# Starting the V stage for one token tile among the gate batches of the other, with second-key one-hots on ScalarE

## The chip, the cores and the metric

The kernel runs on one core of a Trainium2 chip. The metric is device time in microseconds. The profile is of one execution; its times count from the span's start.

## The reference, cut to what matters

The program is two transformer blocks for 512 tokens of width 1024, in float32. The change touches only the last part, a feed-forward layer with 16384 experts (`peer_ffn`). Every token picks 16 experts in each of 8 heads: an expert's number is 128 times its first key plus its second key, both from 0 to 127.

```python
sub_scores = einsum('bshpk,hpnk->bshpn', q, subkeys)
top_v, top_i = top_k(sub_scores, 16)                    # 16 best first keys, 16 best second keys
cand   = top_v[..., 0, :, None] + top_v[..., 1, None, :]
best_v, best_pos = top_k(cand.reshape(..., 256), 16)
expert = take(128 * first_key + second_key, best_pos)
gates  = softmax(best_v)
ub  = u[expert]                                         # rows of 1024, one per token and expert
hid = gelu(einsum('tkd,td->tk', ub, x)) * gates
out = einsum('tk,tkd->td', hid, v[expert])
```

The result is scaled, added to the residual, normalised and written.

## The kernel before, in words

The 512 tokens are four tiles of 128. Tiles 0 and 1 are "gathered": for each of 128 slots (8 heads by 16 experts) an indirect DMA brings one row of `u`, later one of `v`, for each token into a buffer of 128 x 1024 f32. There are 32 blocks of 16 such rows (`BLOCKS`), 512 rows in all, in a ring of 9 buffers. POOL issues the gathers (L1279), each after the row 9 places earlier is used. VectorE uses a row by a dot product (`u`, L2583) or by adding it, weighted, to a sum (`v`, L2597). Some `v` rows are used on TensorE instead, by a matmul with a diagonal matrix of weights (`PE_ROWS`, `row_half`, L1912).

Tiles 2 and 3 are "dense": their 256 tokens are multiplied with all experts. First 128 tiles of `u` are streamed (`u` stage, L1893), giving `hg[:, n, :]` for first key n. Then a gate matrix is multiplied into `hg`, and then 128 tiles of `v` (512 KB each, 4 buffers, issued by SP in order) are streamed through TensorE (V stage, L1928). For each tile of `v` TensorE makes four products: two token tiles by two halves of 512 columns, summed in PSUM banks 0 to 3.

The gates come in 64 batches of 4 tokens; batches 0 to 31 are tile 2, batches 32 to 63 tile 3. For a batch b:

- second-key one-hots for 4 tokens, 128 x 512: VectorE compares an iota with PSUM bank 3 (L2615)
- first-key one-hots times gate, 128 x 128 for each token: token 0 by VectorE (L2619), tokens 1 and 2 by ScalarE (a Square, L1084, then a Relu, L1088), token 3 by POOL (L1287)
- four 128 x 128 matmuls on TensorE (`gate_batch`, L1882), which count up `mix_mm`
- VectorE multiplies the result into `hg` (`mix`, L2626), which counts up `mixed`

The one-hots of batches from 20 on have two buffers, so each engine waits before batch b until `mix_mm` says that batch b-2 is through (POOL has four buffers and waits for b-4). The matmuls of batch b wait for `mixed` of batch b-3.

Batches 0 to 19 run beside the end of the `u` stage. Batches 20 to 63 run in a stretch of their own, `gate_matrices` on VectorE, a loop on each other engine; below it is called the gate stretch. In it VectorE takes no row. TensorE takes the 16 rows of `PE_HOLE` (rows 238 to 253), half a row behind most batches, with diagonals from ScalarE (4) and VectorE (12), and POOL issues 14 gathers (`HOLE_NEXT`), one after the batch's one-hot column. The V stage begins when all 64 batches are mixed:

```python
pe.wait_ge(s("mixed"), ND // 4)
for n in range(NKEYS):
    ...
    for i in range(2):
        for half in range(2):
            ins = pe.matmul(ps[:, 2 * i + half, :], hg[:, n, P * i:P * i + P], stream[j][:, 4 * half:4 * half + 4, :],
```

After the gate stretch VectorE takes rows 254 and 255 and then works through six top-k searches of tile 1 (`top_keys`, with rows between their steps); their scores are loaded by POOL (`load_scores`) once `mix_mm` is 64. After these it takes a row whenever one has landed. At the end, in blocks 29 to 31 (from row 475), every second row goes to TensorE (`PE_TAIL`), whose queue has them behind the V stage.

Of the kernel before, what the change touches and what calls it, by code (L numbers as in the profile page):

```python
# [22 lines left out]
P = 128  # L23
# [58 lines left out]
HOLE = TOPK * MIX_AFTER[0] + MIX_AFTER[1] + 1  # L82
PE_HOLE = [divmod(HOLE + r, TOPK) for r in range(TOPK)]
PE_TAIL = [(b, k) for b in (29, 30, 31) for k in range(11 if b == 29 else 1, TOPK, 2)]
PE_TAIL[-2:] = [(31, TOPK - 2), (31, TOPK - 1)]
PE_ROWS = PE_HOLE + PE_TAIL
PE_BLOCKS = sorted({b for b, _ in PE_ROWS})
# [4 lines left out]
NA = 4 * AHEAD  # L92
HOLE_HALF = {AHEAD + 3 + 5 * x // 4: x for x in range(2 * TOPK)}
HOLE_DIAG = {AHEAD + 4 + 5 * (2 * r + 1) // 4: r + DIAGS for r in range(TOPK - DIAGS)}
HOLE_NEXT = [AHEAD + 7 + 5 * (2 * r + 1) // 4 for r in range(14)]

# [93 lines left out]
def build_program(nc, a, out):  # L190
# [22 lines left out]
    with ExitStack() as ctx:  # L213
# [215 lines left out]
        def hots_free(b):  # L429
            return b if b < AHEAD else b - 1  # L430

        def gate_bank(b):
            return ((2, 6, 7) if b < AHEAD else (2, 0, 1))[b % 3]

# [113 lines left out]
        def sync_program(sp):  # L548
# [18 lines left out]
            sp.wait_ge(tr_ready, KD * 5)  # L567
            for m in range(2 * NKEYS):
                if m < STREAM:
                    sp.wait_ge(w_hi, plain_before[max(range(m, NCHUNK, WSLOTS)) + 1])  # L570
                else:
                    n = m - STREAM
                    if n < NKEYS:
                        sp.wait_ge(s("u_mm"), n + 1)
                    else:
                        sp.wait_ge(s("v_mm"), n - NKEYS + 1)
                if m < NKEYS:
                    tile = a["ut"][m]
                else:
                    tile = a["v"][P * (m - NKEYS):P * (m - NKEYS) + P, :]  # L580
                sp.dma_start(stream[m % STREAM][:].rearrange("p a b -> p (a b)"), tile).then_inc(landed[m % STREAM], 16)
                if m == NKEYS + 64:
# [10 lines left out]
        def scalar_program(act):  # L593
# [497 lines left out]
            for n in range(NKEYS):  # L1091
                if n == 96:
                    act.wait_ge(s("head_done"), top_done(0, PEER_HEADS - 1))
                if n == 112:
                    act.wait_ge(s("sc_spilled"), 64)
                if n == 124:
                    act.wait_ge(s("head_done"), top_done(*TOP_ORDER[2 * TOP_AFTER[11] + 1]))
                act.wait_ge(s("u_mm"), n + 1)
                if n < AHEAD_FROM:
                    act.activation(hg[:, n, :], ps[:, n % 2, 0:ND], ACT.Gelu).then_inc(s("hg_ready"), 1)  # L1100
                else:
                    act.activation(ps[:, n % 2, 0:NA], ps[:, n % 2, 0:NA], ACT.Gelu)
                    act.activation(hg[:, n, NA:ND], ps[:, n % 2, NA:ND], ACT.Gelu).then_inc(s("hg_ready"), 1)
                if n in GELU_AT:
                    row_gelu(0, GELU_AT[n])
                if n == 98:
                    act.wait_ge(s("head_done"), top_done(3, PEER_HEADS - 1))
                    act.activation(gates_d[:], gates_d[:], ACT.Exp).then_inc(s("gates_exp"), 1)
                if n == AHEAD_FROM - 3:
                    act.wait_ge(s("slots_tr"), 1)  # L1110
                    act.activation(slot_t[:].rearrange("p a t -> p (a t)"), ps[:, 2, :], ACT.Copy).then_inc(s("slots_ready"), 1)
                    act.wait_ge(s("slots_ready"), 1)
                    link(act.activation(slot_n[:], slot_t[:], ACT.Copy, scale=-1.0))
                    hots(0)
                if AHEAD_FROM - 1 <= n < NKEYS - 1:
                    hots(n - AHEAD_FROM + 2)
            for b in range(AHEAD, ND // 4):
                hots(b)
                if b == AHEAD:
                    row_diags(PE_HOLE[:DIAGS])  # L1120
            for h in range(len(GELU_AT), PEER_HEADS):
# [14 lines left out]
        def gpsimd_program(pool):  # L1136
# [144 lines left out]
            def first_hot(b):  # L1281

                if b >= POOL_HOTS:
                    pool.wait_ge(s("mix_mm"), b - POOL_HOTS + 1)
                for m in HOT_POOL:
                    c = 4 * b + m
                    ins = pool.tensor_scalar(hot_pool[:, b % POOL_HOTS, :], cst[:, C_IOTA:C_IOTA + P], slot_t[:, 1, c:c + 1], slot_t[:, 0, c:c + 1], ALU.is_equal, ALU.mult)  # L1287
                ins.then_inc(s("hot1_pool"), 1)
# [48 lines left out]
        def tensor_program(pe):  # L1337
# [535 lines left out]
            def gate_batch(b):  # L1873
# [6 lines left out]
                for m in range(4):  # L1880
                    first = hot_pool[:, b % POOL_HOTS, :] if m in HOT_POOL else hot1_of(b)[:, m, :]
                    ins = pe.matmul(ps[:, gate_bank(b), P * m:P * m + P], hot2_of(b)[:, m, :], first, start=True, stop=True)  # L1882
# [32 lines left out]
            pe.wait_ge(s("late_mixed"), 1 + NKEYS - AHEAD_FROM)  # L1915
            for b in range(AHEAD, ND // 4):
                gate_batch(b)
                if b in HOLE_HALF:
                    ins = row_half(HOLE_HALF[b] // 2, HOLE_HALF[b] % 2)
                    if HOLE_HALF[b] % 2:  # L1920
                        ins.then_inc(s("pe_row_used"), 1)
            pe.wait_ge(s("mixed"), ND // 4)
            for n in range(NKEYS):
                j, count = tile_count(NKEYS + n)
                pe.wait_ge(landed[j], count)
                for i in range(2):
                    for half in range(2):
                        ins = pe.matmul(ps[:, 2 * i + half, :], hg[:, n, P * i:P * i + P], stream[j][:, 4 * half:4 * half + 4, :],  # L1928
                                        start=n == 0, stop=n == NKEYS - 1)
                ins.then_inc(s("v_mm"), 1)  # L1930
            for r in range(len(PE_HOLE), len(PE_ROWS)):
                ins = row_half(r, 0)
# [5 lines left out]
        def vector_program(v):  # L1938
# [635 lines left out]
            def next_row():  # L2574
# [10 lines left out]
                if k == FIRST_DVE[b] and b in PE_BLOCKS:  # L2585
                    if b == PE_HOLE[0][0]:
                        head_weights(t, h).then_inc(s("wrow_ready"), 1)
                    v.wait_ge(s("wrow_ready"), PE_BLOCKS.index(b) + 1)
# [61 lines left out]

            def hole_diagonal(r):

                b, k = PE_HOLE[r]
                n = TOPK * BLOCKS[b][2] + k
                v.wait_ge(s("pe_row_used"), r - DIAGS + 1)
                v.tensor_scalar(diag[:, r % DIAGS, :], ident, wrow[:, n:n + 1], None, ALU.mult).then_inc(s("diag_ready"), 1)

            def own_sums(t):
# [51 lines left out]

# [109 lines left out]
```

## Time and profile before

| | us |
|---|---|
| median of 3 runs | 2867.69 (2867.66 to 2868.34) |
| span of the profiled execution, first to last instruction | 2863.0 |
| first matmul of batch 20 | 2276.25 |
| end of the matmuls of batch 63 | 2348.75 |
| first V matmul, end of the last | 2349.51, 2798.2 |
| last matmuls of gathered rows start | 2848.96 |

The span is 4.7 us less than the median; that remainder lies outside the first and last instruction. A DMA share of about 1.0 means that all 16 DMA engines were busy all through a stretch. Matmuls are listed as two records for each instruction (an f32 128 x 512 matmul is two records of some 0.59 us which overlap), so a V tile of four matmuls is eight records.

### The profile page before, as it was taken

To read this page: it belongs to the slowest core of one execution; us is meant where nothing else is said; L and a number is where in the kernel's file an instruction comes from. 1 tells how busy PE (TensorE), PEld (TensorE's weight loads), DVE (VectorE), ACT (ScalarE), POOL (GpSimd) and SP (SyncE) were. 2 spreads that over 40 slices of the span, in tenths; PEclk is the share of its full clock that TensorE was granted. 3 is DMA by queue.
4 is the path that set the end of the run, shared out by engine and by line. 5 is a ranking of instruction groups with operands and counts; after the bars stand their busy time and mean duration, and the time that the engine had idled before them with its cause. 6 is when DMAs were issued, how large, how long until landed. Compare 5 with 4: busy or idle time off the path is not lost.

```text
span 2863.0 us, 32244 instructions
## 1 busy us (share of the span) xinstructions
PE 2716.7 (95%) x12062; PEld 2057.0 (72%) x12062; DVE 1595.0 (56%) x3064; ACT 937.4 (33%) x1684; POOL 1362.7 (48%) x1004
## 2 busy tenths in 40 slices
PE   8989999998999899999998789999999999999996
PEld 7856888776888678888777678888888864444442
DVE  1033044476314343440224757999999999756667
ACT  3275343655424333222334433111113670000001
POOL 4432444566446234444352436645446664645445
PEclk9999999999999999999999899999999999999999
DMA  5321233332244136663331035999999849999998
GB/s 164 104 58 30 74 105 92 113 102 70 102 141 145 53 93 194 206 185 123 78 105 38 30 110 205 377 409 408 409 409 385 318 146 409 409 411 409 410 409 327
DMA packets 219373, 598.85 MB, mean 209 GB/s; under 512 B 22337, under 2 KB 47314, under 8 KB 218834
## 3 DMA queue, kind: packets, MB, share of 16 engines
q1 hardware_dynamic: 135280, 300.70, 30.7%
q0 software_dynamic: 75968, 275.81, 24.9%
q10 hardware_dynamic: 7970, 20.28, 2.2%
q8 instruction: 97, 1.59, 0.2%
q14 instruction: 58, 0.48, 0.1%
HBM read 584.84 MB, written 7.41 MB: 207 GB/s over the span
## 4 chain that ended last, share of the span: by engine, by line
PE 72%; DMA 11%; DVE 9%; POOL 3%; ACT 2%; issue 2%; POOLq 0%; DVEq 0%; ACTq 0%; SPq 0%
PE ps L1893 14%; PE ps L1373 14%; PE ps L1374 13%; PE ps L1375 13%; DMA rows<-in_v,expert 6%; DMA rows<-in_u,expert 5%; DVE ps L2597 2%; PE ps L1882 2%; DVE rows L2583 2%; PE ps L1339 1%; POOL wlo L1148 1%; PE ps L1912 1%; PE ps L1472 1%; POOL rows L1279 1%; PE ps L1559 1%
## 5 line engine op out<-in xcount | busy, mean ns | idle before, releaser
L1148 POOL TENSOR_TENSOR wlo<-wraw,whi 128x1024 fp32r<-128x1024 f32 x258 | 627.3, 2442 | 799.5 <-ACT whi L614 709.8
L614 ACT ACTIVATE whi<-wraw 128x1024 fp32r<-128x1024 f32 x258 | 270.0, 1058 | 693.0 <-PE ps L1375 593.4
L1928 PE MATMUL ps<-stream,hg 128*128 128x512 f32 x1024 | 441.7, 594 | 7.8 <-DMA stream<-in_v 7.0
L1893 PE MATMUL ps<-haff,stream 128*128 128x256 f32 x2048 | 445.6, 379 | 2.2 <-ACT stg L1038 2.2
L1373 PE MATMUL ps<-hhi,whi 128*128 128x512 f32 x1088 | 428.4, 394 | 15.6 <-DVE hlo L2059 8.7
L1893 PEld LDWEIGHTS ps<-haff,stream 128*128 128x128 f32 x2048 | 388.0, 190 | 53.8 <-ACT stg L1038 2.4
L1375 PE MATMUL ps<-hhi,wlo 128*128 128x512 f32 x1088 | 425.5, 391 | 0.0
L1374 PE MATMUL ps<-hlo,whi 128*128 128x512 f32 x1088 | 425.3, 391 | 0.0
L1279 POOL DMA_INDIRECT rows<-in_u,expert x256 | 275.6, 1077 | 239.8 <-DVE hid L2583 122.4
L1928 PEld LDWEIGHTS ps<-stream,hg 128*128 128x128 f32 x1024 | 195.2, 191 | 253.6 <-issue 244.8
L2583 DVE CUSTOM_DVE_ANT_0 rows<-rows,h_s 128x1024 f32<-128x1024 f32 x256 | 318.4, 1247 | 83.4 <-DMA rows<-in_u,expert 83.2
L1279 POOL DMA_INDIRECT rows<-in_v,expert x256 | 260.2, 1016 | 211.7 <-DVE ps L2597 107.7
L2597 DVE SCALAR_TENSOR_TENSOR ps<-rows,wrow,ps 128x1024 f32<-128x1024 f32 x219 | 281.5, 1286 | 75.1 <-DMA rows<-in_v,expert 71.6
L1373 PEld LDWEIGHTS ps<-hhi,whi 128*128 128x128 f32 x1088 | 204.8, 188 | 60.5 <-issue 16.2
L1375 PEld LDWEIGHTS ps<-hhi,wlo 128*128 128x128 f32 x1088 | 204.5, 188 | 44.1
L1374 PEld LDWEIGHTS ps<-hlo,whi 128*128 128x128 f32 x1088 | 205.0, 188 | 42.7
L1100 ACT ACTIVATE hg<-ps 128x256 f32<-128x256 f32 x109 | 41.9, 384 | 309.6 <-PE ps L1893 309.6
L1054 ACT ACTIVATE hidg<-hid 128x16 f32<-128x16 f32 x16 | 3.5, 216 | 378.7 <-DVE hid L2583 378.6
L1912 PE MATMUL ps<-rows,diag 128*128 128x512 f32 x140 | 73.0, 632 | 15.9 <-DMA rows<-in_v,expert 15.9
L2009 DVE SCALAR_TENSOR_TENSOR u_out<-ps,grow 128x512 f32<-128x512 f32 x24 | 15.6, 683 | 105.3 <-DMA grow<-in_g_post_ffn 66.5
L2299 DVE SCALAR_TENSOR_TENSOR mod_acc<-wraw,row,mod_acc 128x512 f32<-128x512 f32 x84 | 65.2, 776 | 3.8 <-DMA wraw<-in_w_ada 0.9
L1373 PE MATMUL ps<-whi,hhi 128*128 128x512 f32 x160 | 63.6, 398 | 1.8 <-ACT hhi L1008 1.8
(485 smaller groups left out, 4331.8 us busy)
## 6 DMA issues: line engine op xcount, KB each, us to landing
stream<-in_ut SPq DMA_DIRECT2D x128, 512.0 KB, 6.8
stream<-in_v SPq DMA_DIRECT2D x128, 512.0 KB, 6.8
wraw<-in_w_in SPq DMA_DIRECT2D x96, 512.0 KB, 3.6
wraw<-in_w_ada SPq DMA_DIRECT2D x48, 512.0 KB, 4.1
wraw<-in_w_gu SPq DMA_DIRECT2D x88, 256.0 KB, 3.7
wraw<-in_w_down SPq DMA_DIRECT2D x22, 512.0 KB, 3.5
decs<-acs_kept ACTq DMA_DIRECT2D x16, 512.0 KB, 3.6
wraw<-in_w_br_ssm SPq DMA_DIRECT2D x16, 512.0 KB, 3.5
```

What stands on the lines that cost most here:

```text
L614: act.activation(whi[:, n % WSLOTS, 0:kn, :], wraw[:, n % WSLOTS, 0:kn, :], ACT.Copy).then_inc(w_hi, 1)
L1148: pool.tensor_tensor(wlo[:, n % WSLOTS, 0:kn, :], wraw[:, n % WSLOTS, 0:kn, :], whi[:, n % WSLOTS, 0:kn, :].bitcast(F32), ALU.subtract).th ...
L1279: pool.indirect_dma_start(rows[j][:], None, a[kind], bass.IndirectOffsetOnAxis(ap=expert[:, t, c:c + 1], axis=0)).then_inc(row_landed[j], 16)
L1373: pe.matmul(dst, lh, rh, start=k == 0, stop=False)
L1374: pe.matmul(dst, lh, rl, start=False, stop=False)
L1375: ins = pe.matmul(dst, ll, rh, start=False, stop=k == ktiles - 1)
L1893: ins = pe.matmul(ps[:, n % 2, 0:ND], stream[j][:, k, :], haff2[:, 1, k, :], start=k == 0, stop=k == KD - 1)
L1912: return pe.matmul(ps[:, 6 + half, :], diag[:, r % DIAGS, :], rows[j][:, 512 * half:512 * half + 512], start=r == mine[0], stop=r == mine[-1])
L1928: ins = pe.matmul(ps[:, 2 * i + half, :], hg[:, n, P * i:P * i + P], stream[j][:, 4 * half:4 * half + 4, :], start=n == 0, stop=n == NKEYS ...
L2299: ins = v.scalar_tensor_tensor(acc, wraw[:, n % WSLOTS, kk, :], csil[:, k0 + kk:k0 + kk + 1], acc, ALU.mult, ALU.add)
L2583: v.tensor_tensor_reduce(rows[j][:], rows[j][:], h2_s[:, t, :], 1.0, 0.0, ALU.mult, ALU.add, hid[:, n:n + 1]).then_inc(row_used, 1)
L2597: v.scalar_tensor_tensor(acc, rows[j][:], wrow[:, n:n + 1], acc, ALU.mult, ALU.add).then_inc(row_used, 1)
```

## The change

- `PE_HOLE` is gone: TensorE takes no row in the gate stretch. VectorE takes one row behind each batch from 38 to 63 (`ROW_AFTER`, 26 rows); the two rows after the stretch are gone. POOL issues a gather behind the columns of batches 40 to 63 (24).
- For batches 32 to 63 ScalarE makes the second-key one-hots of all four tokens (four Squares of 128 x 128 and one Relu of 128 x 512 in place) and token 1's first-key one-hot; POOL makes those of tokens 2 and 3 with two buffers each, so it waits for batch b-2; VectorE makes token 0's alone. ScalarE needs the negated second keys in SBUF: one more copy, `slot_k`, at `u` tile 106.
- `gate_batch` uses PSUM banks 2, 6, 7 throughout, so banks 0 and 1 are free.
- The V stage runs in the order `V_ORDER`: first keys 112 to 127 for tile 2 alone, then 0 to 111 for both tiles, then 112 to 127 for tile 3 alone: 144 loads of a `v` tile in place of 128. The first 16 steps stand between the batches of tile 3, one ahead of each two batches, from when batch 31 is mixed.
- The end of the row sums needs no second term, so a VectorE add (L2746) is gone.

```diff
-PE_HOLE = [divmod(HOLE + r, TOPK) for r in range(TOPK)]
+HALF_GATES = P // 4
+LAG = 16
+V_ORDER = [(n, (0,)) for n in range(NKEYS - LAG, NKEYS)] + [(n, (0, 1)) for n in range(NKEYS - LAG)] + [(n, (1,)) for n in range(NKEYS - LAG, NKEYS)]
-PE_ROWS = PE_HOLE + PE_TAIL
+PE_ROWS = PE_TAIL
-HOLE_HALF = {AHEAD + 3 + 5 * x // 4: x for x in range(2 * TOPK)}
-HOLE_DIAG = {AHEAD + 4 + 5 * (2 * r + 1) // 4: r + DIAGS for r in range(TOPK - DIAGS)}
-HOLE_NEXT = [AHEAD + 7 + 5 * (2 * r + 1) // 4 for r in range(14)]
+ROW_AFTER = list(range(HALF_GATES + 6, ND // 4))
+HOLE_NEXT = [m + 2 for m in ROW_AFTER if m + 2 < ND // 4]
+LATE_ACT, LATE_POOL = (1,), (2, 3)
...
+        def hot_pool_slot(b, m):
+            return b % POOL_HOTS if b < HALF_GATES else 2 * (b % 2) + LATE_POOL.index(m)
...
-            return ((2, 6, 7) if b < AHEAD else (2, 0, 1))[b % 3]
+            return (2, 6, 7)[b % 3]
...
-            for m in range(2 * NKEYS):
+            for m in range(NKEYS + len(V_ORDER)):
...
-                    tile = a["v"][P * (m - NKEYS):P * (m - NKEYS) + P, :]
+                    first = P * V_ORDER[m - NKEYS][0]
+                    tile = a["v"][first:first + P, :]
...
+            def late_hots(b):
+
+                act.wait_ge(s("mix_mm"), hots_free(b))
+                second, mine = hot2_of(b), hot1_of(b)
+                for m in range(4):
+                    c = 4 * b + m
+                    act.activation(second[:, m, :], cst[:, C_IOTA:C_IOTA + P], ACT.Square, bias=slot_k[:, c - P:c - P + 1])
+                for m in LATE_ACT:
+                    c = 4 * b + m
+                    ins = act.activation(mine[:, m, :], cst[:, C_IOTA:C_IOTA + P], ACT.Square, bias=slot_n[:, 1, c:c + 1])
+                link(ins)
+                act.activation(second.rearrange("p m n -> p (m n)"), second.rearrange("p m n -> p (m n)"), ACT.Relu, bias=1.0, scale=-1.0)
+                for m in LATE_ACT:
+                    c = 4 * b + m
+                    ins = act.activation(mine[:, m, :], mine[:, m, :], ACT.Relu, bias=slot_t[:, 0, c:c + 1], scale=slot_n[:, 0, c:c + 1])
+                ins.then_inc(s("hot1_act"), 1)
...
             def first_hot(b):
-                if b >= POOL_HOTS:
-                    pool.wait_ge(s("mix_mm"), b - POOL_HOTS + 1)
-                for m in HOT_POOL:
+                free = b - POOL_HOTS + 1 if b < HALF_GATES else b - 1
+                if free > 0:
+                    pool.wait_ge(s("mix_mm"), free)
+                for m in pool_columns(b):
...
-            for b in range(AHEAD, ND // 4):
+            for b in range(AHEAD, HALF_GATES):
                 gate_batch(b)
-                if b in HOLE_HALF:
-                    ins = row_half(HOLE_HALF[b] // 2, HOLE_HALF[b] % 2)
-                    if HOLE_HALF[b] % 2:
-                        ins.then_inc(s("pe_row_used"), 1)
-            pe.wait_ge(s("mixed"), ND // 4)
-            for n in range(NKEYS):
-                j, count = tile_count(NKEYS + n)
+            pe.wait_ge(s("mixed"), HALF_GATES)
+            for m, (n, tiles) in enumerate(V_ORDER):
+                j, count = tile_count(NKEYS + m)
                 pe.wait_ge(landed[j], count)
-                for i in range(2):
+                if m == LAG:
+                    pe.wait_ge(s("mixed"), ND // 4)
+                for i in tiles:
...
                 ins.then_inc(s("v_mm"), 1)
-            for r in range(len(PE_HOLE), len(PE_ROWS)):
+                if m < LAG:
+                    for b in range(HALF_GATES + 2 * m, HALF_GATES + 2 * m + 2):
+                        gate_batch(b)
...
                 for m in range(AHEAD, ND // 4):
                     if m + 1 < ND // 4:
                         hots(m + 1)
                     mix(m)
-                    if m in HOLE_DIAG:
-                        hole_diagonal(HOLE_DIAG[m])
-                v.wait_ge(s("pe_row_used"), TOPK)
+                    if m in ROW_AFTER:
+                        next_row()
...
-                if b == MIX_AFTER[0] + 1:
-                    next_row()
-                    next_row()
...
-                    link(v.tensor_tensor(h2_s[:, 0, :], h2_s[:, 0, :], row_sums(1), ALU.add))
```

## Rows read from the trace of the kernel before

**Rows 1.** The page: DMA issues (issue, count, KB each, median us to landing).

```profile
stream<-in_v SPq DMA_DIRECT2D x128, 512.0 KB, 6.8
```

**Rows 2.** Windows: length, busy us (x records) PE PEld DVE ACT POOL, clock, DMA share, GB/s.

```profile
2276.00:2349.00 73.00, 71.87 (x416) 53.30 (x416) 67.84 (x143) 67.39 (x175) 47.05 (x56) 0.98 0.39 118
...
2355.00:2456.00 101.00, 101.00 (x236) 44.69 (x235) 100.45 (x277) 6.18 (x10) 51.21 (x51) 1.00 1.02 405
2456.00:2800.00 344.00, 335.18 (x777) 147.95 (x775) 213.68 (x279) 16.83 (x30) 171.60 (x169) 0.99 1.03 410
2800.00:2850.00 50.00, 35.92 (x70) 12.62 (x71) 36.66 (x35) 10.30 (x23) 31.22 (x31) 0.96 0.99 388
```

**Rows 3.** The chain that ended last: start, length, what.

```profile
2283.59 0.89 PE ps L1882 x8
...
2606.89 16.50 DMA rows<-in_v,expert
...
2848.96 4.55 PE ps L1912 x6
```

**Rows 4.** Timeline of TensorE: batch 20, end of V stage, first tail rows.

```profile
2276.25 1.62 PE L1882 MATMUL ps<-hot,hot 128*128 128x128 f32 x6 [2.81 <-POOL hot_pool L1287]
...
2791.61 6.60 PE L1928 MATMUL ps<-stream,hg 128*128 128x512 f32 x15
2800.93 7.11 PE L1912 MATMUL ps<-rows,diag 128*128 128x512 f32 x12 [2.72 <-DMA rows<-in_v,expert]
```

**Rows 5.** Timeline of ScalarE in the gate stretch: start, length, instructions.

```profile
2279.90 0.69 ACT L1084 ACTIVATE hot<-cst,slot_n 128x128 f32<-128x128 f32 x2
2280.62 0.88 ACT L1088 ACTIVATE hot<-hot,slot_t,slot_n 128x128 f32<-128x128 f32 x2
2281.41 0.68 ACT L1084 ACTIVATE hot<-cst,slot_n 128x128 f32<-128x128 f32 x2
```

**Rows 6.** Groups of ScalarE, 128 x 512: busy us, mean ns | idle before.

```profile
L742 ACT ACTIVATE xst<-cacc,vec 128x512 f32<-128x512 f32 x16 | 10.8, 725 | 32.2 <-DVE cacc L2145 32.2
...
L1113 ACT ACTIVATE slot_n<-slot_t 128x512 f32<-128x512 f32 x1 | 0.6, 630 | 0.0
```

**Rows 7.** Timeline of POOL in the gate stretch.

```profile
2285.62 1.00 POOL L1279 DMA_INDIRECT rows<-in_v,expert  x1 [0.24 <-PE ps L1912]
2286.66 0.80 POOL L1287 TENSOR_SCALAR hot_pool<-cst,slot_t 128x128 f32<-128x128 f32 x1
...
2290.16 1.59 POOL L1287 TENSOR_SCALAR hot_pool<-cst,slot_t 128x128 f32<-128x128 f32 x2
```

**Rows 8.** Timeline of VectorE: an earlier batch with two rows behind it.

```profile
2251.99 0.68 DVE L2626 TENSOR_TENSOR hg<-hg,ps 128x512 f32<-128x512 f32 x1
2252.59 0.68 DVE L2615 TENSOR_TENSOR hot_ahead<-cst,ps 128x512 f32<-128x512 f32 x1
2253.19 0.34 DVE L2619 TENSOR_SCALAR hot_ahead<-cst,slot_t 128x128 f32<-128x128 f32 x1
...
2253.59 2.67 DVE L2597 SCALAR_TENSOR_TENSOR ps<-rows,wrow,ps 128x1024 f32<-128x1024 f32 x2
2256.18 0.69 DVE L2626 TENSOR_TENSOR hg<-hg,ps 128x512 f32<-128x512 f32 x1
```

**Rows 9.** Timeline of VectorE: mixes of batches 20 and 63; the add that goes.

```profile
2278.33 0.69 DVE L2626 TENSOR_TENSOR hg<-hg,ps 128x512 f32<-128x512 f32 x1 [1.44 <-PE ps L1882]
...
2348.77 0.69 DVE L2626 TENSOR_TENSOR hg<-hg,ps 128x512 f32<-128x512 f32 x1 [0.43 <-PE ps L1882]
...
2387.39 1.22 DVE L2746 TENSOR_TENSOR h_s<-h_s,ps 128x1024 f32<-128x1024 f32 x1
```

**Rows 10.** Windows: granted clock in stretches where TensorE waits.

```profile
1572.00:1576.00 4.00, 2.11 (x21) 1.96 (x18) 3.83 (x9) 3.82 (x6) 3.12 (x3) 1.00 0.00 0
...
1580.00:1584.00 4.00, 3.52 (x32) 3.30 (x32) 1.43 (x3) 3.27 (x14) 0.53 (x1) 0.59 0.00 0
2276.00:2278.00 2.00, 1.75 (x8) 1.78 (x9) 0.89 (x3) 1.37 (x4) 1.03 (x2) 0.54 0.94 342
```

More of the change, by code:

```diff
@@ L413, in build_program @@
         diag = at("diag", CONST, 2.5, [P, DIAGS, P])
+        slot_k = at("slot_k", CONST, 6.75, [P, ND - P])
         hot_pool = at("hot_pool", CONST, 4.5, [P, POOL_HOTS, NKEYS])
@@ L430, in hots_free, with pool_columns @@
             return b if b < AHEAD else b - 1
+        def pool_columns(b):
+            return HOT_POOL if b < HALF_GATES else LATE_POOL
+        def hot_pool_slot(b, m):
+            return b % POOL_HOTS if b < HALF_GATES else 2 * (b % 2) + LATE_POOL.index(m)
         def gate_bank(b):
-            return ((2, 6, 7) if b < AHEAD else (2, 0, 1))[b % 3]
+            return (2, 6, 7)[b % 3]
         def b4(bank, n=4):
@@ L579, in sync_program @@
                 else:
-                    tile = a["v"][P * (m - NKEYS):P * (m - NKEYS) + P, :]
+                    first = P * V_ORDER[m - NKEYS][0]
+                    tile = a["v"][first:first + P, :]
                 sp.dma_start(stream[m % STREAM][:].rearrange("p a b -> p (a b)"), tile).then_inc(landed[m % STREAM], 16)
-                if m == NKEYS + 64:
+                if m == NKEYS + LAG + 64:
                     sp.wait_ge(x_spilled, 48)
@@ L1110, in scalar_program @@
                     act.wait_ge(s("slots_tr"), 1)
-                    act.activation(slot_t[:].rearrange("p a t -> p (a t)"), ps[:, 2, :], ACT.Copy).then_inc(s("slots_ready"), 1)
+                    act.activation(slot_t[:].rearrange("p a t -> p (a t)"), ps[:, 2, :], ACT.Copy)
+                    act.activation(slot_k[:], ps[:, 3, P:ND], ACT.Copy, scale=-1.0).then_inc(s("slots_ready"), 1)
                     act.wait_ge(s("slots_ready"), 1)
@@ L1116, in scalar_program @@
                     hots(n - AHEAD_FROM + 2)
-            for b in range(AHEAD, ND // 4):
+            def late_hots(b):
[14 more added lines that the diff above has]
+            for b in range(AHEAD, HALF_GATES):
                 hots(b)
-                if b == AHEAD:
-                    row_diags(PE_HOLE[:DIAGS])
+            for b in range(HALF_GATES, ND // 4):
+                late_hots(b)
             for h in range(len(GELU_AT), PEER_HEADS):
@@ L1281, in first_hot @@
             def first_hot(b):
-                if b >= POOL_HOTS:
-                    pool.wait_ge(s("mix_mm"), b - POOL_HOTS + 1)
-                for m in HOT_POOL:
+                free = b - POOL_HOTS + 1 if b < HALF_GATES else b - 1
+                if free > 0:
+                    pool.wait_ge(s("mix_mm"), free)
+                for m in pool_columns(b):
                     c = 4 * b + m
-                    ins = pool.tensor_scalar(hot_pool[:, b % POOL_HOTS, :], cst[:, C_IOTA:C_IOTA + P], slot_t[:, 1, c:c + 1], slot_t[:, 0, c:c + 1], ALU.is_equal, ALU.mult)
+                    ins = pool.tensor_scalar(hot_pool[:, hot_pool_slot(b, m), :], cst[:, C_IOTA:C_IOTA + P], slot_t[:, 1, c:c + 1], slot_t[:, 0, c:c + 1], ALU.is_equal, ALU.mult)
                 ins.then_inc(s("hot1_pool"), 1)
@@ L1880, in gate_batch @@
                 for m in range(4):
-                    first = hot_pool[:, b % POOL_HOTS, :] if m in HOT_POOL else hot1_of(b)[:, m, :]
+                    first = hot_pool[:, hot_pool_slot(b, m), :] if m in pool_columns(b) else hot1_of(b)[:, m, :]
                     ins = pe.matmul(ps[:, gate_bank(b), P * m:P * m + P], hot2_of(b)[:, m, :], first, start=True, stop=True)
@@ L1915, in tensor_program @@
             pe.wait_ge(s("late_mixed"), 1 + NKEYS - AHEAD_FROM)
-            for b in range(AHEAD, ND // 4):
+            for b in range(AHEAD, HALF_GATES):
                 gate_batch(b)
-                if b in HOLE_HALF:
-                    ins = row_half(HOLE_HALF[b] // 2, HOLE_HALF[b] % 2)
-                    if HOLE_HALF[b] % 2:
-                        ins.then_inc(s("pe_row_used"), 1)
-            pe.wait_ge(s("mixed"), ND // 4)
-            for n in range(NKEYS):
-                j, count = tile_count(NKEYS + n)
+            pe.wait_ge(s("mixed"), HALF_GATES)
+            for m, (n, tiles) in enumerate(V_ORDER):
+                j, count = tile_count(NKEYS + m)
                 pe.wait_ge(landed[j], count)
-                for i in range(2):
+                if m == LAG:
+                    pe.wait_ge(s("mixed"), ND // 4)
+                for i in tiles:
+                    of_tile = [k for k, (_, t) in enumerate(V_ORDER) if i in t]
                     for half in range(2):
                         ins = pe.matmul(ps[:, 2 * i + half, :], hg[:, n, P * i:P * i + P], stream[j][:, 4 * half:4 * half + 4, :],
-                                        start=n == 0, stop=n == NKEYS - 1)
+                                        start=m == of_tile[0], stop=m == of_tile[-1])
                 ins.then_inc(s("v_mm"), 1)
-            for r in range(len(PE_HOLE), len(PE_ROWS)):
+                if m < LAG:
+                    for b in range(HALF_GATES + 2 * m, HALF_GATES + 2 * m + 2):
+                        gate_batch(b)
+            for r in range(len(PE_ROWS)):
                 ins = row_half(r, 0)
@@ L2585, in next_row @@
                 if k == FIRST_DVE[b] and b in PE_BLOCKS:
-                    if b == PE_HOLE[0][0]:
-                        head_weights(t, h).then_inc(s("wrow_ready"), 1)
                     v.wait_ge(s("wrow_ready"), PE_BLOCKS.index(b) + 1)
@@ L2614, in hots @@
                     v.wait_ge(s("mix_mm"), hots_free(b))
-                v.tensor_tensor(hot2_of(b), cst[:, C_IOTA:C_IOTA + P].unsqueeze(1).to_broadcast([P, 4, P]),
-                                ps[:, 3, 4 * b:4 * b + 4].unsqueeze(2).to_broadcast([P, 4, P]), ALU.is_equal)
+                if b < HALF_GATES:
+                    v.tensor_tensor(hot2_of(b), cst[:, C_IOTA:C_IOTA + P].unsqueeze(1).to_broadcast([P, 4, P]),
+                                    ps[:, 3, 4 * b:4 * b + 4].unsqueeze(2).to_broadcast([P, 4, P]), ALU.is_equal)
                 for m in HOT_DVE:
@@ L2649, in batch_ahead @@
                     gate_matrices()
[L2651 to L2656, printed above, removed]
             def own_sums(t):
@@ L2668, in gate_sums @@
                     return
-                v.wait_ge(s("v_mm"), NKEYS)
+                v.wait_ge(s("v_mm"), 1 + max(m for m, (_, tiles) in enumerate(V_ORDER) if t - 2 in tiles))
                 acc = ps[:, 2 * (t - 2):2 * (t - 2) + 2, :].rearrange("p a b -> p (a b)")
@@ L2698, in gate_matrices @@
             def gate_matrices():
-                later_weights(PE_HOLE[-1][0])
                 v.wait_ge(s("hg_ready"), NKEYS)
```

## The prediction

> **What bounds the kernel now.** I read three views for the bound. The windows by stage come first [rows 2]. In the gate stretch, 2276 to 2349, TensorE is busy 71.87 of 73 us and the DMA engines only 0.39 (118 GB/s). From 2355 on the DMA share is 1.02 to 1.03 at 405 to 410 GB/s, and it stays there to 2800; the last 50 us still move 388 GB/s. The reader is to see that one stretch wastes the DMA engines and that everything behind it is limited by them. The chain of waits says the same [rows 3]: through the gate stretch it runs over batch matmuls, later it is made of pieces like 16.50 us of "DMA rows<-in_v,expert", and it ends with the last gathered rows at 2848.96. TensorE's timeline agrees: when the V stage ends at 2798.2, TensorE waits 2.72 us for a gathered row [rows 4]. So V matmuls do not set the end, though TensorE is busy all the while; the landing of rows does.
>
> One load, a `v` tile or a gathered row, is 128 x 1024 f32 = 524288 bytes, the 512 KB of [rows 1]. At 410 GB/s it costs 1.28 us [rows 2]. That is my price for every load behind the gate stretch.
>
> **The change, part by part.** I call T(b) the end of batch b's matmuls. Now T(63) is 2348.75, just ahead of its mix at 2348.77 [rows 9]. Everything after T(63) keeps its order in the new kernel: scores load, searches with rows between, full V tiles, tail. So I need T(63) new, and how many loads are done by then.
>
> *Batches 20 to 31.* Work for each is as now, without TensorE's rows. The first mix stays at 2278.33: batch 20 waits for POOL's column, which isn't touched [rows 4, 9]. The pace is ScalarE's: from one pair of Squares to the next is 1.51 us [rows 5]; VectorE needs about 0.60 + 0.60 + 0.34 = 1.54 at most [rows 8]. I take 1.5: T(31) = 2278.3 + 11 x 1.5 = 2294.8, T(30) = 2293.3.
>
> *ScalarE, batches 32 to 63.* It takes over four Squares and a wide Relu and gives one Square and one Relu to POOL. Two Squares take 0.69, two Relus 0.88, and 0.79 passes from the first Relu to the next Square, so a Relu spaces 0.395 and overlaps by 0.09; a Square spaces 0.30 [rows 5]. The 128 x 512 Relu isn't in the trace: a 128 x 512 activation is 630 ns from SBUF with plain constants, 725 with an operand from a tile [rows 6], so 0.54 to 0.63 after the overlap. A batch costs 5 x 0.30 + 0.09 + 0.04 for the link + 0.54 to 0.63 + 0.395 = 2.57 to 2.66 us. I take 2.6, nearer the plain one, as scale and bias are constants.
>
> [...]
>
> *POOL.* Two columns take 1.59 us, a gather 0.24 of idle + 1.00 + 0.04 to the next column [rows 7]: 2.87 us for a batch with gather (40 to 63), 1.6 without. The gather waits for a row nine places back, which VectorE uses behind batch b-2: mix 0.60 and a row 1.30 [rows 8], some 2.1 us after T(b-2), while POOL's own columns take 1.6 from there. So it waits 0.5 once, then POOL's own pace keeps it behind.
>
> *VectorE* needs 0.60 + 0.34 + 1.30 = 2.2 a batch [rows 8], *TensorE* 2 x 0.89 [rows 3] and a V half tile for two batches. A V record takes 101/236 = 0.428 us in a full stage [rows 2], a half tile four of them, 1.71: 3.5 us for two batches. Both hide under POOL's 5.7. So I cost the 16 V steps and the 26 rows at nothing in here; what hides them is ScalarE's and POOL's pace. The 16 tiles and 24 gathers are 40 x 1.28 = 51 us of DMA in a stretch of over 100, so they are hidden too. The added `slot_k` copy is under 0.3 us on ScalarE in the `u` stage, where it waits for TensorE anyway: nothing.
>
> *T(63) new.* Batch 32 stands behind the first V step: mixed at 2295.5, V to 2297.2, T(32) = 2298.1. ScalarE ends the one-hots of 33 at 2293.3 + 2.7 + 2.6 = 2298.6, T(33) = 2299.6. Six batches at 2.6: T(38) = 2312.6, T(39) = 2315.2. POOL makes batch 40's columns from 2312.6, its gather ends at 2316.0; 22 periods of 2.87 later, at 2379.1, it begins batch 63's columns. With 1.59, 0.24 and 0.89, T(63) = 2381.8. The stretch ends 33 us later.
>
> *What is given back.* Before, rows 238 to 255 were used when the searches begin (16 in the stretch, two behind it); now rows 238 to 263. Eight loads are gone from the DMA-bound rest: 8 x 1.28 = 10.2 us (ten if I count by gathers issued at T(63): 12.8). Loads of V tiles left at T(63) are 128 before, 144 - 16 = 128 after: no difference, the 16 repeated loads have eaten what the early start saves on the DMA engines. TensorE does have 16 x 1.71 = 27.4 us less to do, but it isn't the bound. The dropped add saves 1.22 us [rows 9], as VectorE is busy 100.45 of 101 us there [rows 2].
>
> *Sum.* +33.0 - 10.2 - 1.2 = +21.6 us. On the span of 2863.0 this gives 2884.6; with the 4.7 us that lie around the span, 2889.3. The median of the runs is 2867.7, so I say 2890.
>
> *Bounds.* Low: POOL's gathers hidden, ScalarE's 2.57 all through: T(63) = 2299.6 + 30 x 2.57 = 2376.7, +28 - 12.8 - 1.2 = +14; at VectorE's 2.2 a batch T(63) = 2365.6, +17 - 12.8 - 1.2 = +3. High: TensorE at its lower clock, next.
>
> **The rivals.**
>
> *The clock falls in the late batches.* TensorE would be busy 3.5 of 5.7 us, with a wait near 2 us in each two batches. After a wait of 2.81 us the granted clock was 0.54, the 1.2 GHz level, and six records took 1.62 us [rows 4, 10]. Busy 2.11 of 4 us left it at 1.00 at first, and 4 us later it was 0.59 [rows 10]. At 1.2 GHz two batches and a V step take 7.0 us, more than POOL's 5.7, so TensorE would become the bound: 16 x 7.0 = 112, T(63) = 2295.5 + 112 = 2407.5, +59 - 11 = +48, 2915. But then TensorE has no waits, which speaks for recovery; half the time gives 2902. Against it: in the present stretch, busy nearly throughout, the clock was 0.98 [rows 2]. By the Trainium skill ("TensorE: Matmul & The Clock Gate", section "HAM oscillation — how this bites in real kernels") bursts with waits between can fall back to the low clock again and again; that would be this rival, somewhere from 2895 to 2915.
>
> *Not slower: the V stage on TensorE sets the end after all.* Then the 27.4 us of V work done early count in full. With T(63) 28 to 33 us later this is +1 to +6; if the late batches go at VectorE's 2.2 us, 17 - 27.4 = -10, 2858. It decides only if the rows have slack at the end of the V stage; the price turns negative once a late batch is under about 2.5 us. For it: TensorE is busy 335 of 344 us [rows 2]. Against it: the 2.72 us wait for a row at the end of V [rows 4], and DMA at 1.03 throughout [rows 2]. With slack in the rows and 2.5 us a batch it is 2867.
>
> *The late batches go at VectorE's pace* with the DMA bound standing: +3, 2871. ScalarE's seven instructions at 2.57 speak against it.
>
> **How the numbers follow.** My forecast, POOL's and ScalarE's pace with the clock mostly held, has 0.62; the clock rival 0.25; the V stage as bound 0.08, of it half faster; VectorE's pace 0.05. A difference of 0.2%, 5.7 us, is about what a measurement of this kernel can tell from none. Faster: 0.04. Same: the other half of the V rival and VectorE's pace, 0.04 + 0.05, less what lies beyond: 0.08. Slower: 0.88. The range: low at 2879, a little below the ScalarE bound of +14 (2882); high at 2908, between the clock at half time (2902) and full time (2915). Some 0.12 lie below and 0.08 above.
>
> **What would show it.** Right: the gate stretch ends near 2382 instead of 2349; late batches are 2.6 us apart without gathers and 2.9 with; POOL or ScalarE is what late batch matmuls wait for; DMA share in the stretch 0.5 to 0.6; behind it 409 GB/s and a V stage that ends about 2803 with over 45 loads of rows still to come; last tail matmuls near 2870. Wrong: late batches 2.2 us apart or less; batch matmuls twice as long with a granted clock under 0.8 there; DMA share under 0.95 in 2500 to 2800; or a V stage that ends with its tail rows all landed, which would say that TensorE and not the landing of rows set the end.

## The result and the profile after

The changed kernel takes 2900.91 us (median of 4 runs, 2900.12 to 2902.2) against 2867.97 (4 runs, 2867.66 to 2868.34): ratio 1.0119, 95% interval 1.0107 to 1.0132. That is 32.9 us slower; the prediction said 22 slower, 2890, in a range of 2879 to 2908. The two profiled spans, 2898.2 and 2863.0, differ by 35.2 us; the steps below are counted in these, and 2 us between spans and medians stay unassigned.

The windows of the changed kernel, by stage as in [rows 2] (length, busy us by engine, clock, DMA share, GB/s):

```profile
2276.00:2386.00 110.00, 79.72 (x416) 56.09 (x416) 81.02 (x135) 99.94 (x273) 88.99 (x99) 0.95 0.62 204
2386.00:2430.00 44.00, 43.13 (x95) 18.91 (x95) 37.85 (x112) 3.10 (x5) 16.09 (x18) 0.92 0.81 281
2430.00:2800.00 370.00, 359.43 (x830) 157.86 (x829) 246.18 (x412) 19.96 (x35) 183.98 (x180) 0.99 1.03 409
2800.00:2885.00 85.00, 55.38 (x109) 19.31 (x109) 59.49 (x53) 10.11 (x23) 47.12 (x48) 0.94 1.01 397
```

The gate stretch is 110 us in place of 73, with ScalarE busy 99.94 of it and POOL 88.99. The second line is the surprise: in the 44 us just behind the stretch the DMA share is 0.81. Before, it was 0.61 for the first 6 us behind the stretch and 1.02 from 2355 on [rows 2]. From 2430 on everything is full again, as before.

TensorE's timeline in the changed kernel (start, length): batches 38 and 39 in pieces, batch 63, the first V tile for both token tiles, the end of the V stage and the tail:

```profile
2311.78 0.61 PE L1911 MATMUL ps<-hot,hot 128*128 128x128 f32 x4
2312.23 0.61 PE L1911 MATMUL ps<-hot_pool,hot 128*128 128x128 f32 x4
2314.13 0.68 PE L1911 MATMUL ps<-hot,hot 128*128 128x128 f32 x4 [1.30 <-issue]
2314.65 0.61 PE L1911 MATMUL ps<-hot_pool,hot 128*128 128x128 f32 x4
...
2384.91 0.68 PE L1911 MATMUL ps<-hot,hot 128*128 128x128 f32 x4 [2.80 <-POOL hot_pool L1316]
2385.43 0.61 PE L1911 MATMUL ps<-hot_pool,hot 128*128 128x128 f32 x4
2386.91 5.46 PE L1956 MATMUL ps<-stream,hg 128*128 128x512 f32 x6 [0.87 <-DVE hg L2656]
...
2820.62 1.98 PE L1956 MATMUL ps<-stream,hg 128*128 128x512 f32 x4 [0.59 <-DMA stream<-in_v]
2823.18 1.98 PE L1956 MATMUL ps<-stream,hg 128*128 128x512 f32 x4 [0.58 <-DMA stream<-in_v]
2835.72 9.62 PE L1941 MATMUL ps<-rows,diag 128*128 128x512 f32 x16 [10.55 <-DMA rows<-in_v,expert]
...
2884.13 5.40 PE L1941 MATMUL ps<-rows,diag 128*128 128x512 f32 x8 [3.04 <-DMA rows<-in_v,expert]
```

T(39) is 2315.3; the prediction had 2315.2. T(63) is 2386.0; it had 2381.8. The V stage ends at 2825.2 and TensorE then waits 10.55 us for a gathered row, so the landing of rows sets the end here too, more plainly than before ([rows 4]: 2.72). The last tail matmuls start at 2884.13, 35.2 later than before [rows 3], while T(63) is only 37.3 later. Of the 11.4 us that the prediction wanted back (10.2 for eight loads, 1.2 for the add), 2.1 came back.

ScalarE's timeline for one late batch and the start of the next:

```profile
2331.58 1.27 ACT L1134 ACTIVATE hot<-cst,slot_k 128x128 f32<-128x128 f32 x4
2332.75 0.39 ACT L1137 ACTIVATE hot<-cst,slot_n 128x128 f32<-128x128 f32 x1
2333.17 0.63 ACT L1139 ACTIVATE hot<-hot 128x512 f32<-128x512 f32 x1
2333.71 0.48 ACT L1142 ACTIVATE hot<-hot,slot_t,slot_n 128x128 f32<-128x128 f32 x1
2334.10 1.27 ACT L1134 ACTIVATE hot<-cst,slot_k 128x128 f32<-128x128 f32 x4
```

A batch costs 2334.10 - 2331.58 = 2.52 us; the wide Relu is 0.63, the plain price of [rows 6].

POOL's timeline near the end of the stretch, where it changes pace:

```profile
2355.61 1.66 POOL L1316 TENSOR_SCALAR hot_pool<-cst,slot_t 128x128 f32<-128x128 f32 x2
2357.44 1.03 POOL L1307 DMA_INDIRECT rows<-in_u,expert  x1 [0.17 <-issue]
2358.51 1.58 POOL L1316 TENSOR_SCALAR hot_pool<-cst,slot_t 128x128 f32<-128x128 f32 x2
2360.26 1.02 POOL L1307 DMA_INDIRECT rows<-in_u,expert  x1 [0.17 <-issue]
2361.32 2.64 POOL L1316 TENSOR_SCALAR hot_pool<-cst,slot_t 128x128 f32<-128x128 f32 x2
...
2365.20 2.64 POOL L1316 TENSOR_SCALAR hot_pool<-cst,slot_t 128x128 f32<-128x128 f32 x2
```

and VectorE's at the same time:

```profile
2359.91 1.28 DVE L2626 SCALAR_TENSOR_TENSOR ps<-rows,wrow,ps 128x1024 f32<-128x1024 f32 x1
...
2362.12 1.25 DVE L2614 CUSTOM_DVE_ANT_0 rows<-rows,h_s 128x1024 f32<-128x1024 f32 x1
...
2365.98 1.26 DVE L2614 CUSTOM_DVE_ANT_0 rows<-rows,h_s 128x1024 f32<-128x1024 f32 x1
```

POOL's cycle is 2.81 (2358.51 to 2361.32). From 2316.09 to 2384.66 POOL's timeline has no wait of more than 0.17 us, so POOL's queue alone sets T(63). At 2361.32 its pace changes: two columns take 2.64 in place of 1.58. What is new there is that VectorE's row is a `u` row: it reads two operands from SBUF (L2614), where a `v` row adds to PSUM (L2626). Beside `v` rows two columns take 1.57 to 1.68, also after 2340.42, when POOL's own gathers have turned to `u` rows.

POOL's timeline behind the stretch:

```profile
2406.53 0.94 POOL L1307 DMA_INDIRECT rows<-in_u,expert  x1 [0.60 <-DVE hid L2614]
2423.47 0.58 POOL L1298 DMA_DIRECT2D tk_last<-sc_kept  x1 [16.00 <-DVE expert L2592]
2424.36 0.98 POOL L1307 DMA_INDIRECT rows<-in_u,expert  x1 [0.30 <-issue]
```

For 16.00 us POOL issues no gather. It stands at `load_scores(11)`, which has its place in POOL's queue ahead of gather 281 and waits for the end of the second search (L2592). Before the change the searches began at row 256, and row 271, which frees the buffer for the last gather ahead of the load, was used at 2385.3, 0.7 us before the second search ended. Now they begin at row 264: POOL comes to the load eight rows early and waits there, with eight gathers queued behind it. Windows of the changed kernel over that time:

```profile
2410.00:2420.00 10.00, 10.00 (x24) 4.37 (x23) 9.97 (x30) 0.00 (x0) 0.00 (x0) 1.00 0.72 270
2420.00:2430.00 10.00, 10.00 (x25) 4.43 (x24) 6.94 (x20) 0.00 (x0) 5.01 (x6) 1.00 0.66 204
```

At 410 GB/s, (140 + 206) GB/s x 10 us = 3.5 MB are not moved, 8.4 us of DMA: the lead of eight rows, lost again.

### The profile page after: what moved, and what is told of

It is laid out like the page before. It is cut to its first block, busy times and chain, and to the rows that moved or that the text cites. A ratio compares the mean times of both kernels' runs of the same rounds, so it can differ in the third digit from the quotient of the medians.

```text
span 2898.2 us, 32224 instructions
## 1 busy us (share of the span) xinstructions
PE 2706.1 (93%) x11998; PEld 2047.0 (71%) x11998; DVE 1598.6 (55%) x3035; ACT 969.0 (33%) x1777; POOL 1388.7 (48%) x1036
## 3 DMA queue, kind: packets, MB, share of 16 engines
q8 instruction: 96, 1.57, 0.2%
## 4 chain that ended last, share of the span: by engine, by line
PE 54%; DMA 18%; DVE 18%; POOL 5%; issue 3%; ACT 2%; POOLq 0%; DVEq 0%; ACTq 0%; SPq 0%
PE ps L1402 13%; PE ps L1404 12%; PE ps L1403 12%; DMA rows<-in_u,expert 10%; DMA rows<-in_v,expert 8%; DVE rows L2614 4%; DVE ps L2626 4%; POOL rows L1307 2%; POOL hot_pool L1316 1%; PE ps L1368 1%; POOL wlo L1176 1%; PE ps L1501 1%; PE ps L1922 1%; PE ps L1588 1%; PE ps L1590 1%
## 5 line engine op out<-in xcount | busy, mean ns | idle before, releaser
L1956 PE MATMUL ps<-stream,hg 128*128 128x512 f32 x1024 | 455.1, 603 | 18.3 <-DMA stream<-in_v 16.6
L1307 POOL DMA_INDIRECT rows<-in_u,expert x256 | 267.8, 1046 | 242.4 <-DVE hid L2614 127.4
L2614 DVE CUSTOM_DVE_ANT_0 rows<-rows,h_s 128x1024 f32<-128x1024 f32 x256 | 321.1, 1255 | 85.1 <-DMA rows<-in_u,expert 79.8
L2626 DVE SCALAR_TENSOR_TENSOR ps<-rows,wrow,ps 128x1024 f32<-128x1024 f32 x235 | 302.1, 1286 | 81.9 <-DMA rows<-in_v,expert 76.6
L1316 POOL TENSOR_SCALAR hot_pool<-cst,slot_t 128x128 f32<-128x128 f32 x96 | 83.6, 877 | 17.2 <-PE ps L1911 15.2
```

What stands on the lines that cost most here:

```text
L1307: pool.indirect_dma_start(rows[j][:], None, a[kind], bass.IndirectOffsetOnAxis(ap=expert[:, t, c:c + 1], axis=0)).then_inc(row_landed[j], 16)
L1316: ins = pool.tensor_scalar(hot_pool[:, hot_pool_slot(b, m), :], cst[:, C_IOTA:C_IOTA + P], slot_t[:, 1, c:c + 1], slot_t[:, 0, c:c + 1], A ...
L2614: v.tensor_tensor_reduce(rows[j][:], rows[j][:], h2_s[:, t, :], 1.0, 0.0, ALU.mult, ALU.add, hid[:, n:n + 1]).then_inc(row_used, 1)
L2626: v.scalar_tensor_tensor(acc, rows[j][:], wrow[:, n:n + 1], acc, ALU.mult, ALU.add).then_inc(row_used, 1)
```

## The experiments

Each edit is to the changed kernel. The runs of the kernel before on the same chip were at 2866.4 (first four) and 2867.2 us (the others); I compare by ratio to these. 0.1% is 2.9 us. Each ratio has an interval of some 0.0015 to either side, so a difference of two is known to about 5.5 us; where figures below agree more closely than that, the runs do not show it.

**The scores load eight gathers later (`scores_later`).**

```diff
-                        if b - 2 == 15:
-                            load_scores(TOP_AFTER[b - 2] - 2)
+                    if TOPK * b + k == 289:
+                        load_scores(11)
```

> The changed kernel with one edit: POOL issues the third scores load eight gathers later in its queue (ahead of gather 289 in place of 281). Theory: in the changed kernel the eight rows taken earlier were lost again because POOL stood 16.00 us at this load, waiting for the second search, with gathers queued behind it; the DMA engines lost about 3.5 MB, 8.5 us. So the wait goes, the DMA share from 2410 to 2430 rises from 0.7 to above 0.95, and the time falls by 8 to 9 us, from 2901 to about 2892. Rival: the rows of that stretch are held by VectorE's searches anyway and the queue wait costs nothing: 2901, no change.

Measured: 2893.66 us, ratio 1.0092 (1.0078 to 1.0106), against 1.0119: 7.7 us less. POOL's timeline has the load without a wait, and the window behind the stretch is full:

```profile
2423.32 0.60 POOL L1298 DMA_DIRECT2D tk_last<-sc_kept  x1
```

```profile
2386.00:2430.00 44.00, 43.35 (x98) 19.35 (x99) 40.98 (x120) 3.09 (x5) 21.77 (x24) 0.96 0.98 367
```

The share rises from 0.81 to 0.98. The last mix, at 2385.82 against 2386.08, has hardly moved, so the gain lies behind the stretch. The wait at the load cost most of what the lead of eight rows was worth.

**No early V steps (`lag0`).**

```diff
-LAG = 16
+LAG = 0
...
-            pe.wait_ge(s("mixed"), HALF_GATES)
+            for b in range(HALF_GATES, ND // 4):
+                gate_batch(b)
```

> The changed kernel without the early V steps: all gate batches first, then 128 V tiles for both token tiles, 128 loads in place of 144; rows, one-hots and their engines as in the changed kernel. Theory (the landing of rows sets the end): the loads left behind the gate stretch are the same 128 tiles and the same rows, so the time stays within 4 us of 2901, although TensorE has 27 us more to do behind the stretch; the stretch itself keeps POOL's 2.8 us a batch. Rival (the V stage on TensorE sets the end): 27 us slower, 2928. Rival (the 16 repeated loads cost their time): 20 us faster, 2881.

Measured: 2902.87 us, ratio 1.0124 (1.0108 to 1.0139): 1.4 us more, inside the interval. TensorE's timeline has the V stage to 2842.0, 16.8 later than in the changed kernel. In this profile, taken of the longest of the four runs (2905.98), the last tail matmuls start at 2890.24, 6.1 later; 4.5 of these are there already at the last mix:

```profile
2789.44 52.52 PE L1957 MATMUL ps<-stream,hg 128*128 128x512 f32 x122
2841.80 3.94 PE L1941 MATMUL ps<-rows,diag 128*128 128x512 f32 x8
```

Both rivals fall: the early V steps neither bring their 27 us nor cost their 16 loads. The run also shows a low clock in the late batches. Without V steps TensorE has little to do in the late batches, and a window of this run gives the granted clock as 0.50, the 1.2 GHz level:

```profile
2350.00:2375.00 25.00, 16.76 (x67) 14.53 (x66) 18.18 (x28) 21.10 (x58) 23.38 (x24) 0.50 0.58 168
```

yet its last mix is at 2390.54, only 4.5 us after that of the changed kernel. From 2318.47 to its last column POOL's timeline has no wait above 0.17 us here either, so at this clock too POOL's queue sets the pace. 2.4 of the 4.5 us are there at 2318.47, the rest lies in POOL's own cycles.

**No repeated loads (`no_reload`).** The last 16 V steps use what the stream buffers hold, so tile 3 lacks its right last 16 products.

```diff
-            for m in range(NKEYS + len(V_ORDER)):
+            for m in range(2 * NKEYS):
...
-                pe.wait_ge(landed[j], count)
+                if m < NKEYS:
+                    pe.wait_ge(landed[j], count)
```

> The changed kernel without the last 16 tile loads: the last 16 V steps, for tile 3 alone, multiply what the four stream buffers then hold, so tile 3's result lacks its right last 16 tiles; TensorE's work is the same. Theory (the landing of rows sets the end): 16 loads less behind the gate stretch are 16 x 1.28 = 20.5 us, 2880. Rival (the V stage on TensorE sets the end): the last 16 steps, 2.56 us apart in the changed kernel, go at 1.71: 14 us. Rival (POOL's or VectorE's work on rows sets the end): under 5 us.

Measured: 2880.88 us, ratio 1.0047 (1.0032 to 1.0063): 20.6 us less, against 16 x 1.28 = 20.5. The V rival's 14 us is not what happened: the V stage ends at 2808.6, 16.5 earlier, and TensorE then waits 5.50 us for a row. A load behind the stretch costs its full 1.28 us, as far as the interval tells. (Set beside `lag0`: leaving out the early steps with their loads saves nothing, since the 16 loads that go there lie inside the stretch, where the DMA engines are idle. Of the 144 loads the first 16 are free, the last 128 are not.)

**One column for POOL (`pool_one`).** VectorE takes token 2's first-key one-hot.

```diff
-LATE_ACT, LATE_POOL = (1,), (2, 3)
+LATE_ACT, LATE_POOL = (1,), (3,)
...
-                for m in HOT_DVE:
+                for m in (HOT_DVE if b < HALF_GATES else (0, 2)):
```

> The changed kernel with VectorE making token 2's first-key one-hot too in batches 32 to 63, so POOL has one column. Theory: POOL's pace (two columns and a gather, 2.81 us, and columns that stretch by 1.06 us beside u rows) sets the batches with rows; with one column ScalarE's 2.52 us takes over: 24 batches by 0.29 and 4 us of stretching, the gate stretch ends about 10 us earlier, near 2376, and the time falls to about 2891. Rival: ScalarE or the semaphores' round trip sets the pace already: no change, 2901. Rival: VectorE's added column makes it the bound (0.27 + 0.27 + 0.60 + 1.29 = 2.4 us): still under 2.52, so it would show only where rows land late.

Measured: 2891.18 us, ratio 1.0084 (1.0069 to 1.0099): 10.0 us less. The last mix is at 2376.59. ScalarE is now busy nearly all the time, VectorE too with the column it took over (24.62 of 25 us), and POOL 21:

```profile
2350.00:2375.00 25.00, 18.70 (x100) 13.09 (x100) 24.62 (x47) 24.68 (x71) 21.06 (x20) 1.00 0.88 304
```

The same window of the changed kernel has ScalarE at 19.84 and POOL at 23.37. POOL set the pace there, as predicted. ScalarE is the next bound, with a batch each 2.51 us and no wait, and VectorE is close behind it. The first `u` row, at 2359.74, shows here too: POOL's one column beside it takes 1.88 in place of 0.81.

**No `u` rows in the stretch (`v_rows`).**

```diff
-ROW_AFTER = list(range(HALF_GATES + 6, ND // 4))
+ROW_AFTER = list(range(HALF_GATES + 6, HALF_GATES + 24))
```

> The changed kernel with 18 rows in the gate stretch in place of 26: VectorE takes none of the u rows there (behind batches 38 to 55 only). Theory: the last 8 batches fall to ScalarE's 2.52 us and POOL's columns no longer stretch, so the stretch ends some 6 us earlier; the eight rows less cost nothing, since their lead was lost at POOL's scores load, which now comes at the right place in the queue: time 2895 to 2896. Rival (the prediction's term: eight rows earlier are worth 8 x 1.28 = 10 us at the end): 10 - 6 = 4 us slower, 2905.

Measured: 2894.79 us, ratio 1.0095 (1.008 to 1.0111): 6.9 us less, with eight rows fewer taken early. The last mix is at 2378.53, 7.5 us earlier, and POOL's columns keep their length to the end (eight in 6.22 us, 0.78 each):

```profile
2361.23 1.67 POOL L1316 TENSOR_SCALAR hot_pool<-cst,slot_t 128x128 f32<-128x128 f32 x2
2363.07 1.01 POOL L1307 DMA_INDIRECT rows<-in_u,expert  x1 [0.17 <-issue]
2364.12 6.22 POOL L1316 TENSOR_SCALAR hot_pool<-cst,slot_t 128x128 f32<-128x128 f32 x8
...
2379.06 1.21 POOL L1298 DMA_DIRECT2D tk_last<-sc_kept  x2 [3.91 <-PE ps L1911]
```

The edit also takes six of POOL's gathers out of the stretch, so the 7.5 us are not the longer columns alone: in the changed kernel the columns and gathers that run long beside `u` rows come to 4.8 us, and without gathers the batches fall from 2.81 to ScalarE's 2.52. So the eight `u` rows cost the stretch 7.5 us, and with the load where it stands they gave nothing back. With the load moved they about pay for themselves: `scores_later`, which has them, takes 2893.66.

**The one-hots divided as before (`vector_second`).** VectorE makes the second keys again, in all batches; early V steps and rows stay.

```diff
-            return HOT_POOL if b < HALF_GATES else LATE_POOL
+            return HOT_POOL
...
-            for b in range(AHEAD, HALF_GATES):
-                hots(b)
-            for b in range(HALF_GATES, ND // 4):
-                late_hots(b)
+            for b in range(AHEAD, ND // 4):
+                hots(b)
```

> The changed kernel with the one-hots divided as before the change in all batches: VectorE the second keys and token 0, ScalarE tokens 1 and 2, POOL token 3; early V steps and 26 rows behind the batches stay. Theory: VectorE becomes the bound of the batches with rows at 0.60 + 0.60 + 0.27 + 1.29 = 2.76 us, no worse than POOL's 2.81 with its stretches, and the six late batches without rows go at TensorE's 1.75 in place of 2.52: the gate stretch ends 5 to 8 us earlier and the time is 2893 to 2896, so moving the second keys to ScalarE gained nothing. Rival (the move to ScalarE is what makes room for the rows): VectorE's batches take 2.76 and more, the time rises by up to 10 us, 2911.

Measured: 2892.89 us, ratio 1.0092 (1.0077 to 1.0108): 7.7 us less than the changed kernel. VectorE's period was expected at 2.76. Its timeline has 2.96 where the column (L2647) takes 0.80 or 1.00 in place of 0.34, and 2.64 from 2338.22 on:

```profile
2332.29 0.67 DVE L2643 TENSOR_TENSOR hot<-cst,ps 128x512 f32<-128x512 f32 x1
2332.89 1.00 DVE L2647 TENSOR_SCALAR hot<-cst,slot_t 128x128 f32<-128x128 f32 x1
2333.46 0.68 DVE L2654 TENSOR_TENSOR hg<-hg,ps 128x512 f32<-128x512 f32 x1
2334.06 1.28 DVE L2624 SCALAR_TENSOR_TENSOR ps<-rows,wrow,ps 128x1024 f32<-128x1024 f32 x1
2335.25 0.68 DVE L2643 TENSOR_TENSOR hot<-cst,ps 128x512 f32<-128x512 f32 x1
...
2338.22 0.67 DVE L2643 TENSOR_TENSOR hot<-cst,ps 128x512 f32<-128x512 f32 x1
2338.81 0.34 DVE L2647 TENSOR_SCALAR hot<-cst,slot_t 128x128 f32<-128x128 f32 x1
```

The last mix is at 2378.21. Moving the second keys to ScalarE, and with them a second column to POOL, gained nothing: it turned VectorE's 2.6 to 3.0 into POOL's 2.8.

**The mends together (`pool_one_later`, `vector_second_later`).** The edits of `pool_one` and of `vector_second`, each with that of `scores_later`.

> The two mends that helped singly, together: VectorE makes token 2's first-key one-hot, POOL one column, and the third scores load stands eight gathers later. Theory: the two costs are apart in place (pace of the batches; POOL's wait at the load), so they add: 2901 - 10 - 8 = 2883, still 16 us above the kernel before, as the gate stretch ends 27 us later than there and only eight rows and an add come back. Rival (both free the same time): 2890.

> The one-hots divided as before the change in all batches, and the third scores load eight gathers later. Theory: the scores load is worth its 8 us whatever the division: 8 us under the same division without it, about 2886. Rival (the lead of eight rows is used up by VectorE's fuller stretch): no gain over it, 2894.

Measured: 2882.13 us, ratio 1.0053 (1.0039 to 1.0067), 18.9 us less than the changed kernel, which is 10.0 + 7.7 and 1.2 more; and 2884.09 us, ratio 1.0065 (1.005 to 1.0081), 7.7 less than without the later load. The two costs are apart and add. In all three runs with the load moved the prediction's rule, the delay of the stretch less 11.4 us, comes out within the interval: 37.1 - 11.4 = 25.7 against a measured 26.4 (`scores_later`), 26.2 - 11.4 = 14.8 against 15.2, and 30.4 - 11.4 = 19.0 against 18.6. Neither version beats the kernel before, and no run points to one that would: with all that is mended the stretch still ends 26 us later than before (last mix at 2375.00 against 2348.77 [rows 9]) for eight rows and an add.

## Why the prediction was right or wrong

**The bound: right.** The landing of rows sets the end. `no_reload` gives 20.6 us for 16 loads, close to the predicted 1.28 each; `lag0` gives none for 27 us of V work. The V rival (the V stage sets the end) is out: TensorE waits 10.55 us for rows behind it. The V stage did end 22 us later than the 2803 that I expected, as I priced its last 16 steps at TensorE's 1.71 us and they took 2.56 (last section); TensorE waits for rows behind it all the same.

**Batches 20 to 39: right.** T(39) 2315.3 against 2315.2. ScalarE's batch is 2.52 against 2.57 to 2.66 priced. That the end agrees to 0.1 us is in part luck: T(33) came 0.5 late (2300.15 against 2299.6), and six batches at 2.52 in place of 2.6 took it back.

**Batches 40 to 63: right bound, mis-sized end.** POOL's cycle was 2.81 against 2.87, but T(63) is 2386.0 against 2381.8. The term "22 periods of 2.87" left out that VectorE's `u` rows hold POOL's columns and gathers up: 1.06 us each for three of the last batches, some 0.7, 0.5 and 0.4 for others. The first 16 periods took 2.83 each, to 2361.32; the last six took 21.1 us in place of 17.2. `v_rows`, `pool_one` and the changed kernel's own batches with `v` rows show it: the columns run long beside `u` rows only. The Trainium skill ("SBUF — State Buffer", section "Who interferes with whom") says that a VectorE instruction with two SBUF inputs contends with a GpSimd instruction that reads SBUF; the trace agrees, 2.64 beside a `u` row and 1.58 beside a `v` row, whose second input is PSUM. I had priced every row by a `v` row [rows 8] and every column by [rows 7], where no row stands beside it.

**What is given back: wrong.** This is the step that failed. "Eight loads are gone from the DMA-bound rest: 8 x 1.28 = 10.2 us" rested on "everything after T(63) keeps its order in the new kernel". Order was kept, but not the distance between queues: POOL's scores load stays ahead of gather 281 while VectorE's searches start eight rows later in the row order, and the load waits 16.00 us for a search. With the add, 11.4 us should have come back and 2.1 did. `scores_later` shows it: moved by eight gathers, the load waits for nothing and 7.7 of the missing 9.3 us return. I counted the loads left at T(63) and did not walk the queue behind it. The add's 1.2 us I counted on top of the loads, although the DMA engines were full there (1.02 [rows 2]) and a VectorE instruction less need not shorten that; no run separates it.

**The sum.** +21.6 became +35.2 between the spans: 4.3 more in the stretch, 9.3 not given back. The time lies in the stated range, but by luck: the part of the range above 2890 stood there for the clock rival, and other costs filled it.

**The clock rival: seen, not what set the time.** The granted clock was 0.93 and 0.88 in the windows 2325 to 2350 and 2350 to 2375. At 2334.86, behind a wait of TensorE of 1.67 us, four records of a batch took 1.07 us in place of 0.68. The pairs of batches did not come 7.0 us apart, as this rival had them: POOL's queue ran on without a wait beside the slow matmuls, so they did not set T(63). The same holds in `lag0` at 0.50. Whether slower V steps shifted POOL's columns against the `u` rows, and cost something in that way, was not separated.

## What to carry to other kernels

A stretch that is bound by one engine is not shortened by moving its work to the next engine; find each engine's cycle for one step and look at the highest. And when a change shifts how far one queue is ahead, walk every other queue past the shift for waits that were placed by count: here a load placed by row number stood 16 us at a search placed by the loop.

## What the runs showed of the hardware

- In the last V steps, where rows and V tiles together want more than the DMA engines give, the two queues get about equal parts: from 2780 to 2822 the gathers' queue moved 9.32 MB and that of the tiles 7.86. The last 16 V steps, which use a tile in 1.71 us, are mostly 2.56 us apart (2820.62 to 2823.18), twice the 1.28 of one load. The earlier steps, 3.42 us a tile, were held up little (TensorE busy 359 of 370 us). The Trainium skill ("DMA: Bandwidth & Descriptors", section "Queues, rings and completion order") says that each DMA engine takes the queues in turn, packet by packet, and the 2.56 agrees. This (16 x 0.85 = 13.6 us) and the stretch that ended 4.2 us late are most of why the V stage ended at 2825 and not at 2803.
- POOL and VectorE run longer beside each other, in both directions. POOL's two columns take 2.64 us beside a `u` row and 1.58 beside a `v` row. In `vector_second` VectorE's 128 x 128 column takes 1.00 at 2332.89, beside a gather that POOL issues from 2332.65 to 2333.67, and 0.34 at 2338.81, ahead of the next gather at 2339.07.
